# A polyphase depthwise convolution with 32 phases of 4 channels instead of 16 phases of 8 channels, on 8 cores

### What is the reference?

```python
def mixer_conformer_conv(h, w_in, conv_w, conv_b, ln_g, ln_b, w_out):
    proj = jnp.einsum("btd,de->bte", h, w_in)                 # (B, T, 3*D_INNER)
    ua, ub, z = jnp.split(proj, 3, axis=-1)
    u = ua * jax.nn.sigmoid(ub)                                # GLU
    v = jax.nn.silu(layernorm(causal_dwconv(u, conv_w, conv_b), ln_g, ln_b))
    return jnp.einsum("bte,ed->btd", jax.nn.silu(z) * v, w_out)
```

### What was edited?

The number of phases goes from 16 to 32. `CH` = 4 channels stand together in a matmul, `GP` = 32 groups, a row of U has `NQ` = 129 columns. 31 taps now reach over two neighbouring columns of 32 positions and not three of 16, so there are `ND` = 2 shifts. A call of `conv` makes 4 groups x 2 shifts = 8 matmuls of 128 columns. `move_u` runs 32 times for each j, with rows of 129 numbers to 4 partitions. `VT` holds 512 numbers for each of 4 pieces, each with a load, a slot and a semaphore of its own. ScalarE's evacuation makes four instructions for a call, VectorE's one. `fold` gets one more step. `WAB` has three slots, the loads of `WZ` are placed anew, `CVB` takes 4 phases x 128 columns, and the stage's buffers get new addresses.

```diff
-PH = 16
+PH = 32
+CH = 128 // PH
+GP = 128 // CH
+GU = GP // 8
-NPARW = 4 + 2 + 16
+TP = 512 // QV
+HQ = HALO // PH
+ND = HQ + 1
+NPARW = 4 + 2 + GP
+NWAB = 3
-WZ_EARLY = [0, 1, 2, 3, 4, 5, 6, 7, 14]
-WZ_LATE = [[8, 9], [10, 11], [12, 13], [15]]
+WZ_EARLY = [0, 1, 2, 3, 4, 5]
+WZ_LATE = [[6, 7], [8, 9], [10, 11, 12, 13], [14, 15]]
...
-    vp_d = nc.dram_tensor("vp", [JC, 128, 768], F32, kind="ExternalInput").ap()
+    vp_d = nc.dram_tensor("vp", [JC, 4, 128, 2 * GU * ND * PH], F32, kind="ExternalInput").ap()
...
-        CW = [at(f"CW{i}", [16, 3, 128], BF16, 66048 + 12288 * i) for i in range(2)]
-        VT = [at(f"VT{i}", [768], F32, 90624 + 3072 * i) for i in range(2)]
-        WAB = [at(f"WAB{i}", [2, KC, 128], BF16, 98816 + 4096 * i) for i in range(4)]
-        UR = [at(f"UR{i}", [16, NQ], BF16, 115232 + 8256 * i) for i in range(2)]
-        U = [at(f"U{i}", [PH, NQ], BF16, 140000 - 8256 * i) for i in range(2)]
+        CW = [at(f"CW{i}", [GP, ND, 128], BF16, 66048 + 16384 * i) for i in range(2)]
+        WAB = [at(f"WAB{i}", [2, KC, 128], BF16, 98816 + 4096 * i) for i in range(NWAB)]
+        VT = [at(f"VT{i}", [2 * GU * ND * PH], F32, 111104 + 2048 * i) for i in range(4)]
+        UR = [at(f"UR{i}", [GP, NQ], BF16, 119296 + 8256 * i) for i in range(2)]
+        U = [at(f"U{i}", [PH, NQ], BF16, 135808 + 8256 * i) for i in range(2)]
...
                 if cu >= 4:
-                    e.wait_ge(s_cva if cu % 2 == 0 else s_cvd, 2 * ((cu - 4) // 2 + 1))
+                    if cu % 2 == 0:
+                        e.wait_ge(s_cva, GU * ((cu - 4) // 2 + 1))
+                    else:
+                        e.wait_ge(s_cvd, (cu - 4) // 2 + 1)
                 bank = banks[cbank[cu % 4]]
-                for gl in range(2):
-                    g = 2 * g2 + gl
-                    for d in range(3):
-                        ins = e.matmul(bank[:, gl * QV:(gl + 1) * QV], lhsT=CW[j % 2][:, g, d, :], rhs=UR[j % 2][:, g, 2 - d:2 - d + QV],
-                                       start=(d == 0), stop=(d == 2))
+                for gl in range(GU):
+                    g = GU * g2 + gl
+                    for d in range(ND):
+                        ins = e.matmul(bank[:, gl * QV:(gl + 1) * QV], lhsT=CW[j % 2][:, g, d, :], rhs=UR[j % 2][:, g, HQ - d:HQ - d + QV],
+                                       start=(d == 0), stop=(d == ND - 1))
                 ins.then_inc(s_cv, 1)
 
...
-                    g = 2 * g2 + gl
-                    e.activation(out=CVS[qd % 4][:, g % 4, :], in_=banks[cbank[cu % 4]][:, gl * QV:(gl + 1) * QV], func=AF.Identity,
+                for gl in range(GU):
+                    g = GU * g2 + gl
+                    e.activation(out=CVS[qd % 4][:, g % (2 * GU), :], in_=banks[cbank[cu % 4]][:, gl * QV:(gl + 1) * QV], func=AF.Identity,
                                  bias=PARJ[:, j, 6 + g:7 + g], scale=0.5).then_inc(s_cva, 1)
 
...
-                for gl in range(2):
-                    g = 2 * g2 + gl
-                    e.tensor_scalar(out=CVS[qd % 4][:, g % 4, :], in0=banks[cbank[cu % 4]][:, gl * QV:(gl + 1) * QV], scalar1=0.5,
-                                    scalar2=PARJ[:, j, 6 + g:7 + g], op0=ALU.mult, op1=ALU.add).then_inc(s_cvd, 1)
+                bias = PARJ[:, j, 6 + GU * g2:6 + GU * (g2 + 1)].unsqueeze(2).to_broadcast([128, GU, QV])
+                e.scalar_tensor_tensor(out=CVS[qd % 4][:, GU:2 * GU, :], in0=banks[cbank[cu % 4]].rearrange("a (g q) -> a g q", q=QV), scalar=0.5,
+                                       in1=bias, op0=ALU.mult, op1=ALU.add).then_inc(s_cvd, 1)
 
...
+                e.tensor_tensor(out=ACC[a][:, 0:4], in0=ACC[a][:, 0:4], in1=ACC[a][:, 4:8], op=ALU.add).then_inc(s_fold, 1)
+                e.wait_ge(s_fold, n + 1)
...
-                if j >= 4:
-                    e.wait_ge(s_pu, 2 * NT * (j - 3))
-                e.dma_start(out=WAB[j % 4][:].rearrange("a w k m -> a (w k m)"), in_=wab_d[j]).then_inc(d_wab[j % 4], 16)
+                if j >= NWAB:
+                    e.wait_ge(s_pu, 2 * NT * (j - NWAB + 1))
+                e.dma_start(out=WAB[j % NWAB][:].rearrange("a w k m -> a (w k m)"), in_=wab_d[j]).then_inc(d_wab[j % NWAB], 16)
...
-                if b in (14, 18, 22, 26):
+                if b in (14, 18, 22):
                     load_wab((b - 14) // 4)
...
-                if j + 3 < JC:
-                    load_wab(j + 3)
+                if j + 2 < JC:
+                    load_wab(j + 2)
...
-                if j >= 13:
+                if j >= 14:
                     e.wait_ge(s_pu, 2 * NT * j)
-                    for jz in WZ_LATE[j - 13]:
-                        load_wz(jz, d_wzl[j - 13])
-                if j == JC - 1:
-                    e.wait_ge(s_cw, 4 * (JC - 1))
-                    load_wz(WZ_LATE[3][0], d_wzl[3])
+                    for jz in WZ_LATE[j - 14]:
+                        load_wz(jz, d_wzl[j - 14])
...
+                    if j == JC - 1 and qd == 2:
+                        e.wait_ge(s_cw, 4 * JC)
+                        for jz in WZ_LATE[2]:
+                            load_wz(jz, d_wzl[2])
+            e.wait_ge(s_pu, 2 * NT * JC)
+            for jz in WZ_LATE[3]:
+                load_wz(jz, d_wzl[3])
...
-            def load_v(j):
-                if j >= 2:
-                    e.wait_ge(s_cw, 4 * (j - 1))
-                e.dma_start(out=VT[j % 2][:], in_=vp_d[j]).then_inc(d_v[j % 2], 16)
+            def load_v(j, piece):
+                if j >= 1:
+                    e.wait_ge(s_cw, 4 * (j - 1) + piece + 1)
+                e.dma_start(out=VT[piece][:], in_=vp_d[j, piece]).then_inc(d_v[piece], 16)
...
-                e.dma_start(out=UR[j % 2][8 * p:8 * p + 8], in_=U[j % 2][:, p, :]).then_inc(d_ur[j % 2], 16)
+                e.dma_start(out=UR[j % 2][CH * p:CH * p + CH], in_=U[j % 2][:, p, :]).then_inc(d_ur[j % 2], 16)
...
-                e.dma_start(out=CVB[n % NCV][:], in_=CVd[j].rearrange("(p c) g q -> p (c g) q", p=PH)[2 * i:2 * i + 2].rearrange("p c q -> c p q")).then_inc(d_cv[n % NCV], 16)
+                e.dma_start(out=CVB[n % NCV][:], in_=CVd[j].rearrange("(p c) g q -> p (c g) q", p=PH)[TP * i:TP * i + TP].rearrange("p c q -> c p q")).then_inc(d_cv[n % NCV], 16)
...
-                if b == TILES[8][0]:
-                    load_v(0)
-                    load_v(1)
+            e.wait_ge(s_tr2, NBLK)
+            for piece in range(4):
+                load_v(0, piece)
...
-                    if t == 3 and j >= 1 and j + 1 < JC:
-                        load_v(j + 1)
+                    if t > 0 and t % 2 == 0 and j + 1 < JC:
+                        load_v(j + 1, t // 2 - 1)
```

More of the change, by code:

```diff
@@ new lines, in build_nc @@
+        CVS = [at(f"CVS{i}", [2 * GU, QV], F32, 152320 + 4096 * i) for i in range(4)]
+        SG = [at(f"SG{i}", [512], F32, o) for i, o in enumerate((170752, 172800, 168704))]
+        SQ = [at(f"SQ{i}", [2 * GU, QV], F32, 174848 + 4096 * i) for i in range(2)]
+        ACC = [at(f"ACC{i}", [2 * GU, QV], F32, 183040 + 4096 * i) for i in range(2)]
+        WZ = [at(f"WZ{i}", [KC, 128], BF16, o) for i, o in enumerate(
+            [191232 + 2048 * i for i in range(2)] + [202752 + 2048 * i for i in range(4)] + [102912 + 2048 * i for i in range(4)]
+            + [111104 + 2048 * i for i in range(4)] + [98816 + 2048 * i for i in range(2)])]
@@ new lines, in build_nc @@
+        SZB = [[at(f"SZB{g}_{i}", [512], BF16, 66048 + 16384 * g + 1024 * i) for i in range(JC)] for g in range(2)]
+        WOB = at("WOB", [JC, D], BF16, 119296)
+        CVB = [at(f"CVB{i}", [TP, QV], F32, 152320 + 2048 * i) for i in range(NCV)]
+        OB = [at(f"OB{i}", [D], F32, 168704 + 4096 * i) for i in range(3)]
+        SELC = at("SELC", [TP], F32, 202704)
+        SEL = at("SEL", [TP, 128], F32, 180992)
+        JK3 = at("JK3", [D], BF16, 180992)
+        RSTD = [at(f"RSTD{i}", [TP, QV], F32, 183040 + 2048 * i) for i in range(2)]
@@ L219, in sz_slot @@
+        MR = [at(f"MR{i}", [TP, QV], F32, 187136 + 2048 * i) for i in range(2)]
+        CA = at("CA", [QV], F32, 210944)
+        CB = at("CB", [QV], F32, 211456)
         def sz_slot(i, j):
@@ L242, in build_nc @@
         d_h2s = [sem(f"d_h2s{i}") for i in range(3)]
-        d_wab = [sem(f"d_wab{i}") for i in range(4)]
-        d_v = [sem(f"d_v{i}") for i in range(2)]
+        d_wab = [sem(f"d_wab{i}") for i in range(NWAB)]
+        d_v = [sem(f"d_v{i}") for i in range(4)]
         d_ur = [sem(f"d_ur{i}") for i in range(2)]
@@ L454, in spread_rows @@
                 for a, src in ((0, CB), (1, CA)):
-                    for p in range(2):
+                    for p in range(TP):
                         ins = e.matmul(banks[cbank[2 + a]][:, p * QV:(p + 1) * QV], lhsT=SEL[0:PH, p, :], rhs=src[0:PH, :], start=True, stop=True)
@@ L793, in glu @@
                 e.wait_ge(s_sg, u + 1)
-                if t == 0 and j == 1:
-                    e.wait_ge(d_h2s[2], 16 * 11)
                 if t == 0 and j >= 2:
```

116 lines of the change are left out of this document (48 added, 68 removed).

### Where does the old version spend its time?

The page is one execution under the profiler, slowest core; times in us unless marked ns, Lnnn a source line. Parts: engine busy times, 40 slices in busy tenths (PEclk is TensorE's granted clock), DMA queues, the critical chain, the costliest instruction groups (busy, mean ns, idle before and its releaser), DMA issues.

```text
span 2168.5 us, 35470 instructions; the slowest of 8 cores (2162.8 to 2168.5 us)
## 1 busy us (share of the span) xinstructions
PE 2131.9 (98%) x11216; PEld 1087.9 (50%) x11328; DVE 1344.1 (62%) x1934; ACT 697.7 (32%) x1151; POOL 329.6 (15%) x433
## 2 busy tenths in 40 slices
PE   6999999999999999999999999999999999999998
PEld 3555454545454545444445555555555544444443
DVE  5876565656566656543333466666656578888873
ACT  5641111111111111112223233333333454554541
POOL 2420000000000000000101133323232301111112
PEclk9999999999999999999999999999999999999999
DMA  7715230203131200237773455554554475666643
GB/s 214 190 51 102 52 79 20 57 20 79 40 77 38 60 20 20 82 117 228 232 239 122 84 135 129 134 131 129 129 125 119 113 230 170 172 206 174 179 132 140
DMA packets 154698, 258.53 MB, mean 119 GB/s; under 512 B 11697, under 2 KB 114257, under 8 KB 151826
## 3 DMA queue, kind: packets, MB, share of 16 engines
q1 hardware_dynamic: 137842, 186.48, 29.4%
q0 software_dynamic: 16672, 69.77, 14.2%
HBM read 191.94 MB, written 88.24 MB: 129 GB/s over the span
## 4 chain that ended last, share of the span: by engine, by line
PE 97%; DMA 1%; issue 1%; DVE 1%; SPq 0%; ACT 0%; POOL 0%; DVEq 0%; ACTq 0%; POOLq 0%
PE D L353 41%; PE D L402 20%; PE D L372 10%; PE D L440 10%; PE D L480 10%; PE D L420 4%; DMA XS<-xin 1%; PE D L385 1%; PE D L339 1%; PE D L472 0%; DVE XN L726 0%; DVE ACC L831 0%; SPq L1193 0%; PE D L456 0%; SPq L1127 0%
## 5 line engine op out<-in xcount | busy, mean ns | idle before, releaser
L353 PE MATMUL D<-HN,WA 128*128 128x512 bf16 (+2 forms) x4550 | 898.2, 358 | 4.4 <-ACT HN L555 1.4
L353 PEld LDWEIGHTS D<-HN,WA 128*128 128x128 bf16 x4608 | 450.8, 98 | 440.3 <-issue 6.9
L402 PE MATMUL D<-HN,WAB 128*128 128x460 bf16 (+4 forms) x2304 | 466.6, 357 | 0.8 <-DVE U L798 0.8
L402 PEld LDWEIGHTS D<-HN,WAB 128*128 128x128 bf16 x2304 | 224.8, 98 | 204.2 <-issue 1.4
L372 PE MATMUL D<-WOA,GT 128*128 128x512 bf16 (+1 forms) x1030 | 230.7, 379 | 1.5 <-issue 0.2
L440 PE MATMUL D<-HN,WZ 128*128 128x512 bf16 x1024 | 226.2, 379 | 0.0
L756 DVE SCALAR_TENSOR_TENSOR AA<-PC,PAR,AA 128x512 f32<-128x512 f32 (+2 forms) x288 | 200.4, 696 | 31.4 <-DVE AA L752 1.8
L747 DVE TENSOR_TENSOR PC<-D,XV 128x512 f32<-128x512 f32 (+2 forms) x144 | 91.5, 636 | 198.4 <-PE D L353 198.2
L798 DVE SCALAR_TENSOR_TENSOR U<-SG,D 128x460 bf16<-128x460 f32 (+3 forms) x144 | 91.0, 632 | 193.1 <-PE D L402 189.3
L1051 POOL TENSOR_TENSOR ACC<-ACC,CVS 128x1024 f32<-128x1024 f32 x64 | 152.5, 2382 | 359.9 <-DVE CVS L822 354.4
L575 ACT ACTIVATE SZA<-D 128x512 f32<-128x512 f32 (+2 forms) x144 | 79.5, 552 | 329.3 <-PE D L353 329.3
(11 more groups left out here) (92 smaller groups left out, 1628.7 us busy)
## 6 DMA issues: line engine op xcount, KB each, us to landing
CVd<-CVS SPq DMA_DIRECT2D x64, 512.0 KB, 3.5
CVB<-CVd SPq DMA_DIRECT2D x128, 256.0 KB, 3.7
UR<-U SPq DMA_DIRECT2D x256, 64.5 KB
XS<-xin SPq DMA_DIRECT2D x32, 512.0 KB, 5.3
XR<-xin SPq DMA_DIRECT2D x32, 512.0 KB, 4.8
H2d<-H SPq DMA_DIRECT2D x32, 512.0 KB, 5.7
OB<-H2d POOLq DMA_DIRECT2D x32, 512.0 KB, 4.5
out<-OB POOLq DMA_DIRECT2D x31, 512.0 KB, 4.6
```

Source lines behind the costliest of these rows:

```text
L353: ins = e.matmul(bank, lhsT=WA[j % 4][:, wi, kc, :], rhs=HN[:, kc, TOFF[t]:TOFF[t] + TLEN[t]], start=(kc == 0), stop=(kc == KC - 1))
L402: ins = e.matmul(bank, lhsT=WAB[j % 4][:, h, kc, :], rhs=b_view(j, t, HN[:, kc]), start=(kc == 0), stop=(kc == KC - 1))
```

### How long did it take before?

| what | value |
|---|---|
| runs of the kernel | 2168.22 and 2523.01 us, the "median" 2345.61 |
| the profiled execution | 2169.54 us |
| its span, slowest of 8 cores | 2168.5 us (2162.8 to 2168.5) |
| TensorE busy | 2131.9 us, 98% |
| VectorE busy | 1344.1 us, 62% |
| ScalarE busy | 697.7 us, 32% |
| GpSimd busy | 329.6 us, 15% |
| mean granted TensorE clock of each core | 0.997 to 0.999 of full |
| DMA queue of SP (HWDGE), share of 16 engines | 29.4% |
| DMA queue of GpSimd, share of 16 engines | 14.2% |

### Did it help?

The edit cost 6.5% of the run time.

The changed kernel takes 1.0648 times as long as the kernel before, 95% interval 1.0617 to 1.0678 (medians of all runs 2318.59 and 2171.55 us). I had said 2296 us against 2169.5, a ratio of 1.058, and 0.65 for slower. Its profiled execution took 2313.81 us, 1.1 us over the span.

A forecast was written before the change was run, and what follows sets the result against it. TensorE, 98% busy, bounded the kernel before; afterwards the moves' DMA engines would. 2169.5 + 30.8 (start of j = 1's convolution) + 97.4 (14 longer periods) - 1.6 (last calls) = 2296 us, +5.8%; range 2155 to 2460 us.

The forecast's parts named there:

- The convolution call: On TensorE, each call falls from 0.66 to 0.45 us, giving back 26.4 us over the 128 calls.
- VT's late first loads: First four VT loads wait for the last transpose, delaying VectorE's first build; 0 to 2 us, taken as 0.
- A wait in each j for `UR<-U`: TensorE waits once in each j, about 8.6 us, before the first convolution call, with moves on four DMA engines.
- rival 2: TensorE gains nothing because short matmuls wait for their weight loads; 2179 us with free moves; chance 0.05.
- The first convolution of j = 0: TensorE's start after the first burst of moves: 1243.8 instead of 1233.5, +10.3 us.
- SP's issuing: SP's queue issues 32 moves, 4 stores and 4 loads in 24 us for each j, within TensorE's 31.5.
- The sum of 40.1 us for each j: Moves plus other work on four DMA engines take 40.1 us, exceeding TensorE's 31.5 and setting the period.
- the term of 25.1 us for the moves: On four DMA engines, 1024 pieces each at 24.5 ns, half of 49 ns by bytes: 25.1 us for each j.
- "Nothing" for what GpSimd loads between j's: GpSimd's WAB load with three slots is used 66 us later instead of 99, so it costs nothing.
- The clock: TensorE's slower clock after each wait costs nothing; without cover by the moves, 1.6 us a wait.
- The WZ loads: On GpSimd's queue between j's, the last pair is used over 24 us after issue, so they cost nothing.
- Rival 1: Moves don't bind: pieces cost 16 to 22 ns with overlap, or eight engines serve; 31.5 us periods, 2154 us; chance 0.28.

The follow-up runs named there:

- twice the engines: Kernel before, each move of U cut in two along the columns: 32 moves for each j, 258-byte pieces, still 8 destination partitions; ratio 1.0132.
- the version with both edits: Changed kernel, convolution calls put one projection tile later and loads of WAB and early WZ moved behind the next j's first add_cv; ratio 1.0372.
- one tile later: Changed kernel, convolution calls of each j put after the third projection tile of the next j instead of the second; ratio 1.0323.
- Moving the load alone: Changed kernel, GpSimd's loads of WAB and early WZ moved from the end of each j to behind the next j's first add_cv; ratio 1.0525.
- The fillers: Changed kernel, 32 extra 512-column matmuls on TensorE before its wait for UR<-U in each j but the last; ratio 1.0478.
- half of the moves: Changed kernel, U's moves of the odd phases left out from j = 2 on, leaving part of the convolution's input stale; ratio 1.0150.
- the kernel before cut by partitions: Kernel before, each move of U cut in two halves of 4 destination partitions, 64 pieces of 516 bytes each; ratio 1.0001.

### Why the prediction came out as it did

**Right.** The convolution call: 0.45 us by the starts in the timeline (the 231 ns in the row of the profile are spans that overlap). By the rule of the Trainium skill, "TensorE: Matmul & The Clock Gate", section "Back-to-back issue gap" (about 81 ns for a 128-column matmul with its load), it would be 0.65; the timeline has 0.45, so rival 2 is out. VectorE's build: 2318 ns for 2380, hidden. VT's late first loads: 2.6 us of VectorE's, 1.7 of TensorE's, within the 0 to 2 that I gave. A wait in each j for `UR<-U`, by four DMA engines: alone, the moves of 1447.5 to 1452.7 keep this share, in the columns of the earlier trace rows:
```profile
1447.50:1452.70 5.20, 5.20 (x23) 2.66 (x24) 0.00 (x0) 1.70 (x5) 0.00 (x0) 0.60 0.26 42
```
0.26 of 16 engines is four. The semaphore of the moves has 5 updates for each move in this trace and 9 in that of the kernel before, one more than four and eight. This agrees with the rule that I had cited from the Trainium skill, "DMA: Bandwidth & Descriptors", section "Why a DMA increments its semaphore by 16 and not by 1". That four engines with 1024 pieces each are what costs is shown by the runs: half of the pieces, or twice the engines, takes nearly all of the steady loss away.

**Right by luck.** The first convolution of j = 0: 1243.8 forecast, 1243.6 found. The forecast had 25.1 us of pieces from 1217 on; at 20 ns a piece they end by 1238.9. The rest is SP's issuing, which took until 1238.8, and a last landing after 5.3 us:
```profile
1211.41 27.35 SPq L1181 DMA_DIRECT2D UR<-U  x32
```

**The sum of 40.1 us for each j came near 41.4 by luck.** Its failed step is "I take 40.1, near the middle of the four", and in it the term of 25.1 us for the moves. It took a price of 49 ns from a queue on eight engines, halved it for the bytes, and kept it for each engine when they became four. Measured in queues, a piece of 516 bytes takes 52 ns on eight engines and 27 on four, one of 258 bytes 55 ns on eight and 20 on four. So the term is 20.2 us and not 25.1, and the sum 35.2; the version with both edits, at 36.0 to 36.7, agrees with that but doesn't pin it down. The other 5 us are two terms that I had at nothing:
- "Nothing" for what GpSimd loads between j's. I followed the WAB load to its user and didn't ask what it meets. Its issue comes 3.1 us after the last tile of u. In the kernel before the last move of a j is issued 0.7 us after that tile and has landed when the load's data begin (1417.5 and 1418.2 for j = 5); of the four moves here, the last issued 3.5 us after the tile, three have not (1438.7). Shown by the two packet windows, and by the wait falling when latency is given (one tile later takes the loss from 6.5% to 3.2% by the ratios, from some 142 us to between 78 and 107 by the times). Moving the load alone gave back less, as I read it because the bound stood behind it.
- The clock, "I cost this at nothing, as it slows TensorE while it is ahead of the moves". It is ahead only at the wait. Behind it the moves of the next j start from TensorE's own tiles, so 2.3 us of slow matmuls come back in every period. The fillers show it, 25 to 37 us over the kernel.

**The WZ loads, "nothing", failed as well.** I had looked at when the last pair is used. Four and two of them now stand at the end of j = 15, before the last moves have landed: 8.0 us of wait with half of the moves, and the period to j = 15 is 9.6 us longer in the changed kernel, where the sum had one of its fourteen periods of +6.96 and a gain of 1.6 behind it. The tail was 1.3 us longer.

**SP's issuing** held as an average (a move costs 0.55 us where nothing holds it up), but in the changed kernel a move took 0.82 to 0.90 us on average in the steady part, and 0.55 in the kernel before cut by partitions. Five issues of 8.9 us, above, I read as the engines' backlog seen from the queue. The long issues come with the four partitions, not with the number of moves: as many to eight took 0.61 to 0.65 us each. So a long issue is a symptom here, not a price.

**Rival 1** gave 2154 us for free moves. Half of the moves gives 2203. Its periods of 31.5 were nearly right (32.5 to 32.8, with 0.6 to 1 us of wait); its start at 1262 wasn't: SP and the moves of two j's took until 1281. With half of the moves from j = 2 on, this change still loses 1.5%, at its two ends.

### What carries over to other kernels?

Cost a DMA by the pieces that each of its engines gets, and find out how many engines it gets; bytes and the share over all sixteen say little when four are full. Take the price of a piece from a row with as many engines as the new shape will have: it was 52 ns on eight and 27 on four for the same piece. A margin between a transfer and its user is also a margin to the next load on the same engines: ask what starts within 5 us after the last piece is ready. And where an engine waits in every round and its own output starts the next round's transfers, the slow clock behind the wait is on the path.
